# How the 24 wide matmuls beside each quarter of a scan turn are dealt over that quarter's bursts

## The chip, the cores and the metric

The kernel is one program that runs on the eight NeuronCores of one Trainium2 chip at once. The metric is the device time in microseconds (us) of the slowest core. Each core has TensorE (PE in the profile, with its weight loads as PEld), VectorE (DVE), ScalarE (ACT), GpSimd (POOL) and SyncE (SP), which here only issues DMAs and waits. Data lies in SBUF, and TensorE's products go to PSUM.

## What is computed

The reference is one layer of a streaming encoder, for a prompt of 2048 rows and a group of 32 rows that continues a cached stream. Both have 1024 columns and share all weights, in float32. Cut to what matters here:

```
mod   = silu(c) @ w_ada + b_ada                      # 6 vectors of 1024 (shifts, scales, gates)
proj  = (rmsnorm(x) * (1 + sc1) + sh1) @ w_in        # 1792 RWKV columns, 1536 attention columns, 2048 gates
# RWKV-7, 8 heads of 64; the state S (64 x 64 per head) runs over all rows in order
xs    = p + (p_prev - p) * mu
S_t   = S_{t-1} (diag(w_t) - kk_t^T (a_t * kk_t)) + v_t^T k_t ;   o_t = S_t r_t
y_r   = (groupnorm(o) + bonus) * g
y_a   = attention of each chunk of 64 rows to itself and the 8 chunks before it
x    += g1 * ((sig(gate_r) * (y_r @ w_br_r) + sig(gate_a) * (y_a @ w_br_a)) @ w_out)
x    += g2 * (relu(h2 @ w_ff1)^2 @ w_ff2)            # h2: normed and modulated x, 4096 hidden columns
y     = rmsnorm(x)
```

The outputs also hold the last state, the last projected row and the newest keys and values of both groups.

## The kernel before

Each core computes its own part of the rows. The state depends on every row before, so a core runs the scan over its whole window of 16 blocks of 128 prompt rows, then over the 32 rows of the second group. The stages follow one another: modulation, first norm and a first part of the input projection (0 to 291 us), the scan (291 to 1061 us), then attention, merge and the MLP (to the end).

**The scan.** `build_rwkv` runs turns 1 to 16, a turn being 128 rows as two halves (chunks) of 64, and a 17th for the 32 rows. The heads are worked on in two groups. Within a turn the products, 64x64 each, turn the 128 rows into matrices from which the state advances in two steps. They come from `tensor_turn` in fixed order: three helpers, `product`, `turned` and `chunk`, issue one step each, count it in `steps_done`, and signal it. DVE, ACT and POOL copy, mask and add what comes out, each in an order written out by hand (`vector_turn`, `scalar_turn`, `pool_front`). Turns 1 to 14 are lean: their rows belong to other cores, so they form no outputs. They have 54 steps; turns 15 and 16 have 66.

**What runs beside it.** After each group of steps `go_on_beside` (in `tensor_turn`) issues some matmuls of a block that has nothing to do with the turn: `BesideScan` computes 41 blocks of the rest of the input projection. One block is a weight tile times rows, in 24 passes (`PASSES`, 3 x 8: the product is split in high and low parts, h_hi x w_hi, h_lo x w_hi, h_hi x w_lo, for 8 pieces of the sum), each one wide matmul of 128x400 or 128x288 into one PSUM bank. A turn is cut in four quarters by its step count (`QUARTERS`, for turns 15 and 16 `OWN_QUARTERS`), and a quarter takes at most one block. Turns 1 to 9 and 14 to 16 have three blocks each, in quarters 1 to 3, turns 10 to 13 four. The last 11 blocks are of another kind (`modulation_products`, L788): three weight tiles of `w_ada` times a two-column vector, 8 passes a tile, each of two matmuls that the profile counts as four. They stand in the last two quarters of turn 13 and in turns 14 to 16. All passes of a block that one call issues are here called a burst. At the end of a quarter the block is complete.

**What is fed and drained.** The weight tile is loaded by DMA, rounded by ACT (`make_hi`, w_hi, L735), and its rest formed by POOL (`make_lo`, w_lo, L740). Rounding of the next tile follows on ACT after the copy out of the last block of a tile (`take`). On POOL, the first operations of the next turn's front, `kk` and `kk_squares` (L1012), follow the w_lo of quarter 3. The modulation tiles rotate through three buffers (two of `w_raw`, one of `proj_mixed`); `load_ada` on SP loads one when the products of the tile that lay there are done. The last projected row is stored to `out_p_shift` by SP in `store_state` (L1579).

**The end of a turn, quarter 3.** For each half, TensorE forms state x kap (names `RH`), adds up `R` and `SA` by two more products, and gives the advance of the state; DVE adds it for one head group (L1416, `Sa`: one input in PSUM, one in SBUF) and multiplies the state by its decay (L1419, `S`: both inputs in SBUF), then the same for the other group. The second half's first product, and the next turn, need that state.

The functions that the change touches, with those that call them:

Of the kernel before, what the change touches and what calls it, by code (L numbers as in the profile page):

```python
# [137 lines left out]
PASSES = 3 * KD  # L138
# [772 lines left out]

QUARTERS = (14, 28, 38, 54)
OWN_QUARTERS = (18, 32, 42, 66)
BURST_AT = (8, 0, 0, 0)


def lean(turn):
    return turn < OWN_TURN
# [12 lines left out]
class Rwkv:  # L931
# [230 lines left out]
    def tensor_turn(self, pe, turn, chunks=CH, beside=None):  # L1162
# [11 lines left out]
        steps_done, entered = [0], set()  # L1174

        quarters = QUARTERS if lean(turn) else OWN_QUARTERS

        def go_on_beside():

            if not beside:  # L1180
                return
            quarter = next(q for q, end in enumerate(quarters) if steps_done[0] <= end)
            first = quarters[quarter - 1] if quarter else 0
            at = steps_done[0] - first
            block = beside.block(turn, quarter)
            if block is None:
                return
            if quarter not in entered:
                entered.add(quarter)
                if quarter == 1:  # L1190
                    self.dve_f.wait(pe, "z", turn + 1)
                if quarter == 3:
                    self.act_f.wait(pe, "g", turn + 1)
            beside.products(pe, block, at if at <= BURST_AT[quarter] else PASSES - quarters[quarter] + steps_done[0])

        def product(bank, s, lhs, rhs, step, g, cs=range(chunks)):
            for j, jj, t, h in each(g, cs):
# [23 lines left out]
        for g in GROUPS_R:  # L1221
            v.wait(pe, ("Sa", CH - 1, g), turn - 1)
            product(x, 0, bh, kap, ("gb", g), g)
            product(x, 1, kap, bh, ("gl", g), g)
        go_on_beside()
        self.dve_f.wait(pe, "kh", turn)
        for g in GROUPS_R:
            a.wait(pe, ("Oa", CH - 1, g), turn - 1)
            turned(y, 0, xs, 8, ("V", g), g)
            turned(y, 1, kh, 0, ("KtT", g), g)  # L1230
        go_on_beside()
        if ahead:
            self.tensor_front(pe, turn + 1, "ss")
        for g in GROUPS_R:
            a.wait(pe, ("Kt", g), turn)
            product(y, 0, kh, kap, ("gk", g), g)
        go_on_beside()
        if not lean(turn):
            for g in GROUPS_R:
# [1236 lines left out]
```

How the kernel before makes its waits and increments, by code:

```python
    def wait(self, eng, step, turn):  # L109
        if turn >= 1 and self.value[turn, step]:
            eng.wait_ge(self.sem, self.value[turn, step])
# [93 lines left out]
    def make_rows(self, pe, s):  # L205
        pe.wait_ge(self.loaded[s], 16)
        for q, rows in enumerate(QUARTER_ROWS):
            mm = pe.matmul(self.ps[0][rows, :], self.k.sil[:, :, s], self.w[:, s % self.NW, q * 512:(q + 1) * 512], start=(s == 0), stop=(s == KD - 1))
        self.rows_s.done(mm, "rows", s + 1)
# [6 lines left out]
    def turn(self, pe):  # L216
        pe.wait_ge(self.kept, 4)
        for j in range(16):
            mm = pe.transpose(self.ps[1][:, 2 * j:2 * j + 2], self.rows[:, j * P:(j + 1) * P], self.k.ident[0:2, 0:2])
        mm.then_inc(self.turned, 1)
# [91 lines left out]
        def load_x(eng, t):  # L312
            _, par, tok, n = tiles[t]
            xn_s.wait(eng, "xn", t - 1)
            if t - 2 >= OWN_TILE0:
                eng.wait_ge(raw_turned, t - 2 - OWN_TILE0 + 1)
            src = k.x_window[t * P:(t + 1) * P, :] if n == P else k.x_sample
            eng.dma_start(xt[0:n, par, :], src).then_inc(x_loaded[par], 16)
# [1 line left out]
        def load_w(eng, n):  # L320
            if n >= 2:
                eng.wait_ge(w_lo_made, n - 1)
            else:
                m.rows_s.wait(eng, "rows", m.NW)
            rt = MIXED[n][0]
            eng.dma_start(w_raw[:, n % 2], w_src[:, :, rt * P:(rt + 1) * P]).then_inc(w_loaded[n % 2], 16)
# [676 lines left out]
    def wait_rows(self, eng, turn):  # L1003
        eng.wait_ge(self.rows_loaded[turn % 2], 16 * ((turn + 1) // 2))
        if turn == LAST:
```

## Time and profile before

| | |
|---|---|
| median of 3 runs | 1472.33 us (1471.89 to 1573.94) |
| profiled execution | 1470.23 us; span of the slowest core (core 1) 1468.3 us |
| spans of the eight cores | 1451.4 to 1468.3 us |
| PE busy, share of the span | 1307.8 us, 89% |
| DVE, ACT, POOL busy | 728.9, 512.0, 324.0 us |
| wide matmuls beside the scan (L763) | 3 x 328 = 984 |

The span is the time from the first to the last instruction of one core. The profiled execution's own time is 1.9 us above its span; the median of the runs is 2.1 us above the profiled execution. Busy time is summed by engine, and matmuls overlap their predecessors by part of their length, so the rate of matmuls is read from the distance of their starts. Where an engine idled before an instruction, the timeline gives in brackets how long, and what ended it. Names without their buffer numbers are those of the program: `wkv_x` and `wkv_y` are the banks into which the scan's products go, `wkv_front` the banks of the blocks beside it, `h_hi_late` and `h_lo_late` the rows, `state` the RWKV state, `kap` and `decays` what stands beside it.

### The profile page before, as it was taken

What the parts mean: (1) busy time and instruction counts of PE and PEld (TensorE: products, weight loads), DVE (VectorE), ACT (ScalarE), POOL (GpSimd) and SP (SyncE); (2) the same over time, 40 slices, a digit from 0 to 9 for tenths busy, and PEclk for the clock granted to TensorE, in tenths of its full rate; (3) what the DMA queues carried; (4) which work ended last, traced back from release to release, by engine and by line L of the source; (5) the groups of instructions that cost most, each with busy time, mean ns of one, the idle gap of its engine ahead of it and who ended that gap; (6) DMA issues with size and microseconds to landing.
All of it is one profiled execution on the core that took longest, in us unless ns stands there. A gap on an engine that the chain in (4) does not pass through costs nothing. (4 is left out here: it accounts for less than half of the span.)

```text
span 1468.3 us, 43894 instructions; the slowest of 8 cores (1451.4 to 1468.3 us)
## 1 busy us (share of the span) xinstructions
PE 1307.8 (89%) x19617; PEld 1182.6 (81%) x19617; DVE 728.9 (50%) x1626; ACT 512.0 (35%) x1130; POOL 324.0 (22%) x295
## 2 busy tenths in 40 slices
PE   3699999899999999999999999986636785999997
PEld 0688999889888889888889888875624685999996
DVE  0564534456454444544444344453537664666564
ACT  1753621133233333332333223322215633544433
POOL 2000001144244434333443223221103101000001
PEclk8699999999999999999999999998767897999998
DMA  8552241122132212122222245322183434555550
GB/s 282 155 155 90 76 118 45 46 71 61 47 76 62 58 43 74 45 69 67 61 59 62 59 119 157 96 82 46 13 237 104 136 105 115 153 163 162 167 160 33
DMA packets 203271, 144.31 MB, mean 98 GB/s; under 512 B 14038, under 2 KB 193604, under 8 KB 202060
## 3 DMA queue, kind: packets, MB, share of 16 engines
q1 hardware_dynamic: 159484, 109.36, 26.2%
q10 hardware_dynamic: 43600, 32.14, 7.8%
q8 instruction: 155, 2.54, 0.7%
q14 instruction: 32, 0.26, 0.1%
HBM read 119.14 MB, written 22.35 MB: 96 GB/s over the span
## 5 line engine op out<-in xcount | busy, mean ns | idle before, releaser
L763 PE MATMUL wkv_front<-h_hi_late,w_hi 128*128 128x400 f32 (+1 forms) x328 | 113.2, 345 | 0.0
L763 PE MATMUL wkv_front<-h_hi_late,w_lo 128*128 128x400 f32 (+1 forms) x328 | 110.9, 338 | 0.0
L763 PE MATMUL wkv_front<-h_lo_late,w_hi 128*128 128x400 f32 (+1 forms) x328 | 110.5, 337 | 0.0
L740 POOL TENSOR_TENSOR w_lo<-w_raw,w_hi 128x1024 fp32r<-128x1024 f32 x33 | 78.9, 2391 | 128.3 <-ACT w_hi L735 119.7
L2297 DVE TENSOR_TENSOR ff_lo<-ff_raw,ff_hi 128x1024 fp32r<-128x1024 f32 x64 | 78.4, 1226 | 41.8 <-ACT ff_hi L2246 41.8
L2007 PE MATMUL ff_ps<-h_hi,ff_hi 128*128 128x288 f32 x256 | 78.3, 306 | 13.6 <-DVE h_lo L2313 13.6
L2246 ACT ACTIVATE ff_hi<-ff_raw 128x1024 fp32r<-128x1024 f32 x64 | 67.6, 1056 | 55.7 <-PE ff_ps L2007 48.9
L2007 PE MATMUL proj_ps<-h_hi_late,h_hi_early 128*128 128x400 f32 (+1 forms) x216 | 78.3, 363 | 0.0
L2007 PE MATMUL proj_ps<-h_lo_late,h_hi_early 128*128 128x400 f32 (+1 forms) x216 | 77.9, 361 | 0.0
L2007 PE MATMUL proj_ps<-h_hi_late,h_lo_early 128*128 128x400 f32 (+1 forms) x216 | 77.7, 360 | 0.0
L2007 PE MATMUL ff_ps<-hidden_hi,ff_hi 128*128 128x288 f32 x256 | 76.5, 299 | 0.6 <-DVE ff_lo L2297 0.6
L2007 PE MATMUL ff_ps<-h_lo,ff_hi 128*128 128x288 f32 x256 | 76.7, 300 | 0.0
L2007 PE MATMUL ff_ps<-h_hi,ff_lo 128*128 128x288 f32 x256 | 76.6, 299 | 0.0
L2007 PE MATMUL ff_ps<-hidden_lo,ff_hi 128*128 128x288 f32 x256 | 75.5, 295 | 0.0
L2007 PE MATMUL ff_ps<-hidden_hi,ff_lo 128*128 128x288 f32 x256 | 75.3, 294 | 0.0
L1530 POOL TENSOR_TENSOR wkv_sum<-wkv_YT,two_identities 128x256 f32<-128x256 f32 x34 | 29.7, 874 | 197.6 <-DVE wkv_YT L1344 197.6
L763 PEld LDWEIGHTS wkv_front<-h_hi_late,w_hi 128*128 128x128 f32 x328 | 61.5, 188 | 5.2
L533 ACT ACTIVATE rows_room<-proj_ps 128x384 f32<-128x384 f32 (+2 forms) x45 | 23.5, 522 | 119.9 <-PE proj_ps L2007 119.8
L763 PEld LDWEIGHTS wkv_front<-h_hi_late,w_lo 128*128 128x128 f32 x328 | 61.6, 188 | 3.9
L763 PEld LDWEIGHTS wkv_front<-h_lo_late,w_hi 128*128 128x128 f32 x328 | 61.7, 188 | 3.5
L1416 DVE TENSOR_TENSOR state<-wkv_x,state 128x128 f32<-128x128 f32 x66 | 18.9, 287 | 86.8 <-PE wkv_x L1214 86.8
L2007 PEld LDWEIGHTS ff_ps<-h_hi,ff_hi 128*128 128x128 f32 x256 | 49.2, 192 | 15.4 <-DVE ff_lo L2297 14.3
(355 smaller groups left out, 3600.5 us busy)
## 6 DMA issues: line engine op xcount, KB each, us to landing
ff_raw<-in_w_ff SPq DMA_DIRECT2D x64, 512.0 KB, 4.1
w_raw<-in_w_in ACTq DMA_DIRECT2D x30, 512.0 KB, 4.9
w_raw<-in_w_ada SPq DMA_DIRECT2D x22, 512.0 KB, 5.6
ada_w<-in_w_ada SPq DMA_DIRECT2D x8, 1024.0 KB, 15.0
x_rows<-in_x_window SPq DMA_DIRECT2D x16, 512.0 KB, 4.8
rows_mixed<-keep_proj SPq DMA_DIRECT2D x14, 576.0 KB, 5.6
w_raw<-in_w_in SPq DMA_DIRECT2D x12, 512.0 KB, 7.0
proj_mixed<-in_w_ada SPq DMA_DIRECT2D x10, 512.0 KB, 4.5
```

The lines of the kernel that those rows point to most:

```text
L533: act.activation(unmixed[:, g % 2, 0:width], ps[g % 2][:, 0:width], ACT.Copy).then_inc(taken, 1)
L740: pool.tensor_tensor(self.lo[:, n % 2], self.raw[:, n % 2], self.hi[:, n % 2].bitcast(F32), ALU.subtract).then_inc(self.lo_made, 1)
L763: mm = pe.matmul(self.bank(g)[:, 0:w], weights[:, n % 2, kk, :], h[:, kk, :], start=(kk == 0 and j == 0), stop=last)
L1416: op(dve.tensor_tensor(S, self.slot_chunk(self.x[g], 0, c), S, ALU.add), ("Sa", c, g))
L1530: o.done(pool.tensor_tensor(self.mine(out, g), self.mine(x, g), bcm(k.ii[:, :], 2 * CH), ALU.add), (name, g), turn)
L2007: mm = pe.matmul(out, w(i), x(kt), start=(first and i == 0 and j == 0), stop=(last and i == n - 1 and j == 2))
L2246: hi_s.done(act.activation(whi[:, u % 2], raw[:, u % NRAW], ACT.Copy), u, 1)
L2297: lo_s.done(dve.tensor_tensor(wlo[:, u % 2], raw[:, u % NRAW], whi[:, u % 2].bitcast(F32), ALU.subtract), u, 1)
```

## The change

The argument that `go_on_beside` passes to `products` is how many of the block's 24 passes shall be done by then. Before, it was the number of steps done in the quarter as long as that is at most `BURST_AT`, and otherwise the 24 passes less the steps still to come, so that the first call of quarters 1 to 3 brought most of them and each later one as many as there were steps since. Now it is 24 times the share of the quarter's steps done, rounded up. `BURST_AT` is gone, and lines below 914 move up by one.

```diff
--- before.py
+++ after.py
@@ -911,7 +911,6 @@
 
 QUARTERS = (14, 28, 38, 54)
 OWN_QUARTERS = (18, 32, 42, 66)
-BURST_AT = (8, 0, 0, 0)
 
 
 def lean(turn):
@@ -1191,7 +1190,7 @@
                     self.dve_f.wait(pe, "z", turn + 1)
                 if quarter == 3:
                     self.act_f.wait(pe, "g", turn + 1)
-            beside.products(pe, block, at if at <= BURST_AT[quarter] else PASSES - quarters[quarter] + steps_done[0])
+            beside.products(pe, block, -(-PASSES * at // (quarters[quarter] - first)))
 
         def product(bank, s, lhs, rhs, step, g, cs=range(chunks)):
             for j, jj, t, h in each(g, cs):
```


The wide matmuls in each burst of a quarter:

| quarter | before | now |
|---|---|---|
| 0 (turns 10 to 13 alone) | 4, 4, 12, 4 | 7, 7, 4, 6 |
| 1 (lean turns) | 14, 6, 4 | 7, 11, 6 |
| 2 (lean turns) | 18, 4, 2 | 10, 10, 4 |
| 3 (lean turns) | 10, 2, 2, 2, 2, 2, 2, 2 | 3, 3, 3, 3, 3, 3, 3, 3 |
| 3 (turns 15, 16) | 2, 2, 4, 4, 2, 2, 4, 4 | the same |

The number of bursts, the blocks, their order and all other matmuls stay. On DVE, ACT, POOL and SP no instruction is added or moved against the others of its engine.

**TensorE, start of quarter 3 of turn 6**, where the first half of the state is advanced (`state,kap` is the product RH, `wkv_RH,wkv_XT` the next). Before:

```order
L1214 MATMUL wkv_x<-state,kap_2838 64x64 x8
L763 MATMUL wkv_front<-h_hi_late,w_hi 128x288
L763 MATMUL wkv_front<-h_lo_late,w_hi 128x288
L763 MATMUL wkv_front<-h_hi_late,w_lo 128x288
L763 MATMUL wkv_front<-h_hi_late,w_hi 128x288
L763 MATMUL wkv_front<-h_lo_late,w_hi 128x288
L763 MATMUL wkv_front<-h_hi_late,w_lo 128x288
L763 MATMUL wkv_front<-h_hi_late,w_hi 128x288
L763 MATMUL wkv_front<-h_lo_late,w_hi 128x288
L763 MATMUL wkv_front<-h_hi_late,w_lo 128x288
L763 MATMUL wkv_front<-h_hi_late,w_hi 128x288
L1214 MATMUL wkv_y<-wkv_RH,wkv_XT 64x64 x8
```

Now:

```order
L1213 MATMUL wkv_x<-state,kap_2838 64x64 x8
L763 MATMUL wkv_front<-h_hi_late,w_hi 128x288
L763 MATMUL wkv_front<-h_lo_late,w_hi 128x288
L763 MATMUL wkv_front<-h_hi_late,w_lo 128x288
L1213 MATMUL wkv_y<-wkv_RH,wkv_XT 64x64 x8
L763 MATMUL wkv_front<-h_hi_late,w_hi 128x288
L763 MATMUL wkv_front<-h_lo_late,w_hi 128x288
L763 MATMUL wkv_front<-h_hi_late,w_lo 128x288
L1213 MATMUL wkv_y<-wkv_R_2834,wkv_QT 64x64 x8
L763 MATMUL wkv_front<-h_hi_late,w_hi 128x288
L763 MATMUL wkv_front<-h_lo_late,w_hi 128x288
L763 MATMUL wkv_front<-h_hi_late,w_lo 128x288
```

Seven of the ten wide matmuls of the first burst have moved behind the products that follow; each later burst has three where it had two.

**TensorE, quarter 2 of turn 16**, a modulation block (`w_raw` and `proj_mixed` hold its tiles, four rows of the profile to a pass). Before:

```order
L1199 MATMUL wkv_x<-wkv_Y,wkv_YT 64x64 x8
L1199 MATMUL wkv_y<-wkv_YT,wkv_Y 64x64 x8
L788 MATMUL wkv_front<-w_raw,silu_c 2x64 x32
L788 MATMUL wkv_front<-proj_mixed,silu_c 2x64 x4
L1199 MATMUL wkv_x<-wkv_power_2824,wkv_power_turned 64x64 x8
L1199 MATMUL wkv_y<-wkv_sum_2826,wkv_power_2824 64x64 x8
L1199 MATMUL wkv_x<-wkv_power_2824,wkv_power_turned 64x64 x8
L1199 MATMUL wkv_y<-wkv_sum_2826,wkv_power_2824 64x64 x8
L788 MATMUL wkv_front<-proj_mixed,silu_c 2x64 x8
L1199 MATMUL wkv_x<-wkv_sum_2827,wkv_power_2825 64x64 x16
L788 MATMUL wkv_front<-proj_mixed,silu_c 2x64 x4
L1145 MATMUL wkv_front<-r_k,pair_ones 128x512
```

Now:

```order
L1198 MATMUL wkv_x<-wkv_Y,wkv_YT 64x64 x8
L1198 MATMUL wkv_y<-wkv_YT,wkv_Y 64x64 x8
L788 MATMUL wkv_front<-w_raw,silu_c 2x64 x20
L1198 MATMUL wkv_x<-wkv_power_2824,wkv_power_turned 64x64 x8
L1198 MATMUL wkv_y<-wkv_sum_2826,wkv_power_2824 64x64 x8
L1198 MATMUL wkv_x<-wkv_power_2824,wkv_power_turned 64x64 x8
L1198 MATMUL wkv_y<-wkv_sum_2826,wkv_power_2824 64x64 x8
L788 MATMUL wkv_front<-w_raw,silu_c 2x64 x12
L788 MATMUL wkv_front<-proj_mixed,silu_c 2x64 x8
L1198 MATMUL wkv_x<-wkv_sum_2827,wkv_power_2825 64x64 x16
L788 MATMUL wkv_front<-proj_mixed,silu_c 2x64 x8
L1144 MATMUL wkv_front<-r_k,pair_ones 128x512
```

Before, the first burst of the quarter ended with the second tile's first use; now it stops after 20 of the first tile's 32, and the second tile starts one burst later.

## Rows read from the trace of the kernel before

**Rows 1.** the cores: us from first to last instruction, mean granted clock

```profile
core 1: 1468.3 us, clock 0.938
core 2: 1463.4 us, clock 0.941
```

**Rows 2.** core 1: window, us, busy PE PEld DVE ACT POOL, clock, DMA, GB/s

```profile
291.00:819.00 528.00, 522.43 (x10654) 466.04 (x10652) 255.85 (x575) 176.24 (x430) 208.94 (x153) 1.00 0.23 63
819.00:1061.00 242.00, 207.99 (x5180) 187.27 (x5175) 110.38 (x265) 63.41 (x184) 54.33 (x51) 0.92 0.32 80
867.00:872.00 5.00, 5.00 (x104) 4.67 (x103) 2.30 (x8) 0.64 (x2) 0.79 (x2) 0.58 0.38 108
1002.00:1006.00 4.00, 3.71 (x68) 3.49 (x70) 0.42 (x1) 0.70 (x2) 0.00 (x0) 0.50 0.62 103
```

**Rows 3.** waits of PE in 291:819: total us, times, longest us

```profile
PE wkv_x L1214 <- DVE state L1419: 2.7, 6, 0.5
PE wkv_x L1199 <- DVE wkv_sum L1341: 1.3, 2, 0.7
```

**Rows 4.** timeline of PE, turn 6: start us, length us, instruction

```profile
531.67 0.34 PE L763 MATMUL wkv_front<-h_lo_late,w_hi 128*128 128x400 f32 x1
534.58 0.34 PE L763 MATMUL wkv_front<-h_hi_late,w_lo 128*128 128x400 f32 x1
540.26 0.29 PE L763 MATMUL wkv_front<-h_lo_late,w_hi 128*128 128x288 f32 x1
541.34 0.29 PE L763 MATMUL wkv_front<-h_hi_late,w_hi 128*128 128x288 f32 x1
```

**Rows 5.** timeline of all engines, end of turn 6

```profile
543.88 1.04 POOL L1012 TENSOR_TENSOR kk<-rows_mixed,channel_vectors 128x512 f32<-128x512 f32 x1
544.79 0.29 DVE L1419 TENSOR_TENSOR state<-state,decays 128x128 f32<-128x128 f32 x1
545.00 1.04 POOL L1012 TENSOR_TENSOR kk_squares<-kk 128x512 f32<-128x512 f32 x1
545.32 0.87 DVE L1419 TENSOR_TENSOR state<-state,decays 128x128 f32<-128x128 f32 x1
546.25 0.45 PE L1214 MATMUL wkv_x<-state,kap 64*64 64x64 f32 x8 [0.52 <-DVE state L1419]
```

**Rows 6.** the same at the end of turn 7

```profile
586.28 1.04 POOL L1012 TENSOR_TENSOR kk_squares<-kk 128x512 f32<-128x512 f32 x1
586.86 0.62 DVE L1419 TENSOR_TENSOR state<-state,decays 128x128 f32<-128x128 f32 x1
```

**Rows 7.** the same at the end of turn 2

```profile
374.88 1.04 POOL L1012 TENSOR_TENSOR kk_squares<-kk 128x512 f32<-128x512 f32 x1
375.86 0.29 DVE L1419 TENSOR_TENSOR state<-state,decays 128x128 f32<-128x128 f32 x1
```

**Rows 8.** timeline of PE in turn 2

```profile
368.16 1.05 PE L1199 MATMUL wkv_x<-wkv_sum,wkv_power 64*64 64x64 f32 x29 [0.65 <-DVE wkv_sum L1341]
```

**Rows 9.** timeline, turn 6, quarter 2: a DVE sum and its product

```profile
518.52 0.42 DVE L1341 TENSOR_TENSOR wkv_sum<-wkv_y,wkv_sum 128x256 f32<-128x256 f32 x1 [0.66 <-PE wkv_y L1199]
521.17 0.68 PE L1199 MATMUL wkv_x<-wkv_sum,wkv_power 64*64 64x64 f32 x16
```

**Rows 10.** timeline of ACT, turn 6, start of quarter 3

```profile
540.43 1.06 ACT L735 ACTIVATE w_hi<-w_raw 128x1024 fp32r<-128x1024 f32 x1 [0.40 <-ACT proj_out L835]
542.05 0.51 ACT L1471 ACTIVATE wkv_R<-wkv_y 128x128 f32<-128x128 f32 x2 [0.56 <-PE wkv_y L1214]
```

**Rows 11.** timeline of DVE, end of turn 14

```profile
907.75 1.17 DVE L1419 TENSOR_TENSOR state<-state,decays 128x128 f32<-128x128 f32 x1
```

**Rows 12.** waits of 990:1004 on the slowest core

```profile
PE wkv_front L788 <- DMA proj_mixed<-in_w_ada: 7.2, 1, 7.2
```

**Rows 13.** timeline of SP (its DMA issues) in 985:1006

```profile
995.97 9.05 SPq L1579 DMA_DIRECT2D out_p_shift<-mask_le  x1
```

**Rows 14.** DMA issues of core 2 in 985:1010: count, KB each, us to landing

```profile
w_raw<-in_w_ada SPq DMA_DIRECT2D x2, 512.0 KB, 16.7
```


## The prediction

> **What bounds the kernel now.** First the cores: the slowest one is core 1, 4.9 us ahead of the next [rows 1], so its trace is the one to read. Then busy time by stretch. From 291 to 819 us, in the scan, TensorE is busy 522.43 of 528.00 us at the full granted clock; the rest of the scan, turns 14 to 17, has it busy 207.99 of 242.00 us at 0.92 [rows 2]. So in the first stretch DVE, ACT and POOL can cost nothing until they keep TensorE waiting, and there is no idle time of more than 5.6 us that a better deal of matmuls could fill. Third, the waits of TensorE in that stretch: six for the state's decay on DVE, 2.7 us in all, and two for a sum on DVE, 1.3 us [rows 3]. These waits are what a new deal can move. Last, the timelines at the places where bursts grow or shrink.
>
> **The dealing by itself costs nothing.** Within a burst one wide matmul follows the other at a fixed distance: 16 intervals in 534.58 - 531.67 us, 0.182 us each at 400 columns, and 8 in 541.34 - 540.26 us, 0.135 us each at 288 [rows 4]. The number of wide matmuls and the number of bursts stay, so TensorE's own work stays. A burst that shrinks brings what follows earlier, one that grows brings it later; the end of a quarter moves only by waits.
>
> **Where bursts shrink, is the wait behind them still covered?** In quarter 1 of turn 6 the first burst goes from 14 to 7, so the product at 521.17 comes 7 x 0.182 = 1.27 us earlier, at 519.90; DVE's sum ends at 518.52 + 0.42 = 518.94 [rows 9]. Covered, with 0.96 us left. At the start of quarter 3 the first burst loses 7: `wkv_R`'s copy on ACT could begin at 542.05 - 7 x 0.135 = 541.10, but ACT rounds a weight tile until 540.43 + 1.06 = 541.49 [rows 10]. The copy's first half is then done about 541.8, and its product comes at about that time. I take 0 and keep up to 0.1 us in each of six turns as the bound. In quarter 0 of turns 10 to 13 and elsewhere a burst loses at most 8, 1.5 us; I take these as covered by the same pattern (bound +0.2 us a turn).
>
> **The exception, turns 1 and 2.** There TensorE already waits for DVE's sum in quarter 2, 0.65 us [rows 8], 1.3 in both [rows 3]. The bursts before it hold 18 + 4 = 22 wide matmuls before and 10 + 10 = 20 now. DVE sets that time, so the two that are no longer ahead come after it: +2 x 0.182 = 0.36 us a turn, **+0.7 us**.
>
> **The main term, the state's decay.** In quarter 3 the first half's state now has 9 wide matmuls ahead of it instead of 14. Its product comes 5 x 0.135 = 0.67 us earlier (0.91 at 400 columns), while POOL's `kk` and `kk_squares` stay, since they follow the end of quarter 2. Why this matters stands in rows 5: DVE's decay takes 0.29 us where it is free (544.79), and 0.87 us, until 546.19, where it was issued inside `kk_squares`, which ends at 545.00 + 1.04 = 546.04. So it ends 0.15 us after POOL's operation. `kk` runs from 543.88 to 544.92, and the first decay would now be issued at 544.12, inside it; the second, 0.53 us behind the first [rows 5], comes inside `kk_squares` whether the first is held or not. Its end stays at 546.19, and so does TensorE's product at 546.25, now with a longer wait than 0.52 us. But 12 of 24 wide matmuls stand behind it now, where 8 did. The turn ends 4 x 0.135 = 0.54 us later. Turns 3, 5, 6, 8, 11 and 12 have this shape: **+3.2 us**.
>
> The Trainium skill, page "SBUF — State Buffer", section "Who interferes with whom", calls this port pair "an exclusive lock": a DVE instruction with two SBUF inputs contends with a GpSimd instruction that reads SBUF, and the later one is fully blocked. The same page, section "A bandwidth-pool intuition that's wrong (but worth ruling out)", has the blocked one start about 0.115 us after the other's end; its whole 0.29 us would then follow, and each pinned turn would cost some 0.25 us more than by the row, an estimate of +2 us on the sum. I go by the row's 0.15 us.
>
> The other turns of the lean kind:
> - Turns 1 and 2 (400 columns): the first decay, at 375.86 and free, comes 0.91 us earlier, at 374.95, just inside `kk_squares` (374.88 to 375.92) [rows 7]. Held until 376.07, it pins the second, 0.53 us behind, to about 376.60; free, that one ended 0.53 us after 375.86 + 0.29, at 376.68. So 0.08 us are gained where 4 x 0.182 = 0.73 are added: +0.65 each, **+1.3 us**. If both slip in ahead of `kk_squares`, it is about 0 to +0.15.
> - Turns 7 and 10: the first decay is held already, 0.62 us, until 587.48, and the second ends 0.53 later, at 588.01 [rows 6]. 0.91 us earlier the first lands at the end of `kk` and the second inside `kk_squares`, which ends at 587.32: 587.47. -0.54 + 0.73, **+0.4 us** for both.
> - Turns 4, 9 and 13: no tile is split on POOL at that point, so `kk` and `kk_squares` are long done and nothing is held: 0.
> - Turn 14: `kk` waited for a DMA, and the first decay is held 1.17 us already [rows 11]. Coming earlier, both are held by the operation before: 1.04 us gained, the operations' distance, against 4 passes of 0.16 us: **-0.4 us**, +-0.7, since the DMA sets it.
> - Turns 15 and 16: quarter 3 is dealt as before.
>
> **The tail.** In the modulation blocks the first burst ends before the first tile does, so the second tile's use and the load into the freed buffer move by one burst, some 3 us. On the slowest core one such load is what TensorE waited for, 7.2 us [rows 12], with the clock at 0.50 in the 4 us behind it [rows 2], 2.0 us more. On core 2 two loads took a median 16.7 us to land [rows 14], in the stretch in which SP's issue of `out_p_shift` takes 9.05 us [rows 13]. Which tile stands behind it now I cannot tell. I take 0, with the bounds -5 (the 9.2 us go, and the slowest core is then another, 4.9 us below [rows 1]) and +6 (core 1 meets a second load as late as its first, 7.2 us, of which one more burst covers about 1).
>
> **Sum:** 0.7 + 3.2 + 1.3 + 0.4 - 0.4 = +5.2 us. Against the profiled execution, 1470.23 us, this gives 1475.4; the median of the runs is 2.1 us above it: **1477 us**. By the bounds of its small terms (-1.2 for turns 1 and 2, -0.7 and +0.7 for turn 14, +0.6 and +0.8 for the covered waits, half a us of chance in the tail) the forecast's own range is 1473 to 1482.
>
> **Rivals.**
> - *B, nothing is pinned.* If the decays run in spite of POOL (POOL's operation is the one that waits), the six waits of 2.7 us go and only the +0.7 of turns 1 and 2 is left: -2.0 us, 1470. For it: the decay at 375.86 took 0.29 us though `kk_squares` had 0.06 us to go [rows 7]. Against it: 0.87, 0.62 and 1.17 us in rows 5, 6 and 11.
> - *C, the tail gives back.* The scan is 5.2 us longer on every core, but the load that TensorE waited 7.2 us for is not late: the slowest core loses up to 4.9 us to the level of the next: 1472.3 + 5.2 - 4.9, about 1473.
> - *D, the tail gets worse.* The second tile's load falls behind the slow store on SP, as a load of core 2 does: 3 to 6 us more, 1480 to 1483.
> - *E, slower by over 2%: the clock.* After the 2.98 us stall before 867 us the granted clock was 0.58 in the 5 us that follow [rows 2], between the levels of 2.4 and 1.2 GHz: 2.1 us lost each time. If the longer waits in quarter 3, about 1 us instead of 0.5, did this twice in a turn over 14 turns, as each half has its waits, it would be 28 x 2.1 = 59 us, 1536; with one fall in each of the eight pinned turns, +17 us, 1494, which is still within 2%. It decides from waits that bring the clock down; against it speaks 1.00 over the whole stretch, its eight waits of 0.5 to 0.7 us included. The Trainium skill, page "TensorE: Matmul & The Clock Gate", section "HAM oscillation — how this bites in real kernels", tells of such a fall in every round of a loop whose matmuls wait for DMA; the waits here are shorter than those.
> - *F, the change does nothing*: the order of TensorE's instructions did change, so this is left out.
>
> **How the numbers follow.** Chances: the forecast 0.55, B 0.17, C 0.12, D 0.12, E 0.04, of which a third is the large form. The range must hold 8 in 10: it takes in B's 1470 and most of D: 1470 to 1483. 2% is 29 us, about what a measurement can tell here from no change; only E's large form passes it. Faster by over 2%: there is no more than 5.6 us of idle time in the first stretch, so 0.01. Slower: 0.02. Same: 0.97.
>
> **What the profile after would show.** Right: at the end of quarter 3 of turns 3, 5, 6, 8, 11 and 12 both decays are long (0.8 to 1 us), the one wait of TensorE on them is about 1 us, and its total in the same stretch rises from 2.7 to some 8 or 9 us; turn 6 takes 0.5 us longer; the wait for the sum rises from 1.3 to 2.0 us. Wrong: `kk_squares` longer than 1.04 us and decays of 0.29 us (B), a wait on `wkv_power_turned`, `wkv_R` or `wkv_SA` that I took as covered, a granted clock under 1.00 between 291 and 819 us (E), or `kk` no longer tied to the end of quarter 2.

## The result: 6 us slower, and where they are

The changed kernel takes 1476.43 us (median of 20 runs), the kernel before 1470.24 (20 runs beside them). The ratio is 1.0041, with a 95% interval of 1.0028 to 1.0054: 6.0 us longer, 4.1 to 7.9. The forecast was 5.2 us more (1477 us, range 1470 to 1483).

In the profiled execution of the changed kernel the cores of the first die ran at a lower clock than the others, so core 5 is read here; in the table below, its means for turns 16 and 17 would be 65 and 29 us over the four cores of the other die. The views answer to those of before; the lines of the changed kernel are one lower.

Waits of TensorE in 291:819 (us in total, times, longest), which answers to [rows 3]:

```profile
PE wkv_x L1213 <- DVE state L1418: 6.9, 16, 0.7
PE wkv_x L1198 <- DVE wkv_sum L1340: 2.0, 2, 1.0
```

Before, these were 2.7 us in 6 waits and 1.3 in 2, on core 5 too. TensorE's busy time on core 5 in the same stretch falls by 5.0 us, as much as the listed waits rise (4.9); the clock stays at 1.00 (window, length, then busy us by engine, clock, DMA; first before, then changed):

```profile
291.00:819.00 528.00, 523.80 (x10694) 467.46 (x10692) 257.68 (x581) 175.69 (x430) 209.18 (x155) 1.00 0.22 63
291.00:819.00 528.00, 518.77 (x10584) 462.39 (x10580) 262.88 (x571) 173.66 (x428) 208.43 (x153) 1.00 0.22 62
```

The timeline at the end of turn 6, which answers to [rows 5]:

```profile
545.93 1.04 POOL L1011 TENSOR_TENSOR kk<-rows_mixed,channel_vectors 128x512 f32<-128x512 f32 x1
546.16 0.95 DVE L1418 TENSOR_TENSOR state<-state,decays 128x128 f32<-128x128 f32 x1
547.05 1.04 POOL L1011 TENSOR_TENSOR kk_squares<-kk 128x512 f32<-128x512 f32 x1
547.17 0.45 PE L1213 MATMUL wkv_x<-state,kap 64*64 64x64 f32 x8 [0.31 <-DVE state L1418]
547.35 0.88 DVE L1418 TENSOR_TENSOR state<-state,decays 128x128 f32<-128x128 f32 x1
548.29 0.45 PE L1213 MATMUL wkv_x<-state,kap 64*64 64x64 f32 x8 [0.67 <-DVE state L1418]
```

Both decays are long now. The first was issued at 546.16, inside `kk` (to 546.97), and ends at 547.11; the second was issued inside `kk_squares` (to 548.09) and ends at 548.23. Each is free 0.14 us after POOL's operation ends. TensorE waits twice (0.31 and 0.67 us) where it waited once (0.52 in [rows 5]).

Since the scan's turns are the same work on each of the eight cores, their lengths can be compared closely. A turn is taken here from its first products (of `kap` and `bh`) to those of the next, and the shortest of the eight cores stands for it, since chance stalls only lengthen. In us, worked out from the traces (the last two columns are means over the cores, of turn 16 and of turn 17 up to its state; counted from the very first of those matmuls, turns 1, 16 and 17 come out about 0.35, 0.5 and 1.4 us longer in every kernel alike, and the other columns the same):

| kernel | 1 | 2 | 3 | 4 | 6 | 7 | 12 | sum 2 to 12 | turn 16 | turn 17 |
|---|---|---|---|---|---|---|---|---|---|---|
| before | 45.49 | 44.54 | 42.05 | 42.65 | 43.33 | 41.80 | 47.33 | 479.2 | 61.5 | 29.0 |
| changed | 46.45 | 45.53 | 42.58 | 42.61 | 43.87 | 42.00 | 47.86 | 483.7 | 64.3 | 30.0 |
| e1_q3_old | 45.89 | 44.91 | 42.07 | 42.66 | 43.36 | 41.81 | 47.35 | 479.7 | 61.9 | 26.8 |
| e2_q3_only | 46.20 | 45.15 | 42.57 | 42.62 | 43.86 | 41.99 | 47.85 | 483.3 | 62.1 | 27.7 |
| e3_kk_after_state | 45.81 | 44.84 | 41.42 | 42.61 | 42.63 | 41.42 | 46.69 | 474.8 | 62.4 | 28.0 |
| e4_mod_old | 46.49 | 45.53 | 42.58 | 42.61 | 43.88 | 42.01 | 47.86 | 483.7 | 62.4 | 27.5 |
| e5_before_kk_after | 45.48 | 44.53 | 41.52 | 42.65 | 42.76 | 41.47 | 46.81 | 475.4 | 61.7 | 27.4 |
| e6_kk_at_state | 46.85 | 45.91 | 42.63 | 43.68 | 43.88 | 42.49 | 47.90 | 487.4 | 62.3 | 28.1 |
| e7_kk_q2_first | 45.25 | 44.32 | 41.54 | 42.65 | 42.75 | 41.46 | 46.82 | 475.2 | 62.2 | 27.5 |
| e8_shift_later | 45.43 | 44.52 | 42.06 | 42.65 | 43.33 | 41.80 | 47.33 | 479.2 | 53.2 | 28.3 |
| e9_shift_rows | 45.45 | 44.53 | 42.06 | 42.65 | 43.33 | 41.80 | 47.33 | 479.2 | 53.4 | 19.6 |
| e11_after_shift_rows | 46.74 | 45.53 | 42.58 | 42.61 | 43.88 | 42.02 | 47.86 | 483.7 | 54.0 | 19.6 |
| e10_best | 45.17 | 44.26 | 41.38 | 42.62 | 42.61 | 41.40 | 46.68 | 474.1 | 53.2 | 19.6 |

Turns 1 to 12 hold 0.96 + 4.5 = 5.5 us of the 6.0. Turns 13 to 17 differ between the cores of one run by several us, so a difference of one or two there says nothing by one profile.

### The profile page after: what moved, and what is told of

It is laid out like the page before. It is cut to its first block and busy times, and to the rows that moved or that the text cites. A ratio compares the mean times of both kernels' runs of the same rounds, so it can differ in the third digit from the quotient of the medians.

```text
span 1490.3 us, 43894 instructions; the slowest of 8 cores (1461.6 to 1490.3 us)
## 1 busy us (share of the span) xinstructions
PE 1320.9 (89%) x19617; PEld 1193.5 (80%) x19617; DVE 739.3 (50%) x1626; ACT 509.9 (34%) x1130; POOL 323.6 (22%) x295
## 5 line engine op out<-in xcount | busy, mean ns | idle before, releaser
L763 PE MATMUL wkv_front<-h_hi_late,w_hi 128*128 128x400 f32 (+1 forms) x328 | 120.0, 366 | 0.0
L763 PE MATMUL wkv_front<-h_hi_late,w_lo 128*128 128x400 f32 (+1 forms) x328 | 106.5, 325 | 0.0
L2006 PE MATMUL proj_ps<-h_hi_late,h_hi_early 128*128 128x400 f32 (+1 forms) x216 | 81.3, 376 | 0.0
L763 PEld LDWEIGHTS wkv_front<-h_hi_late,w_lo 128*128 128x128 f32 x328 | 61.7, 188 | 1.1
L2006 PEld LDWEIGHTS ff_ps<-h_hi,ff_hi 128*128 128x128 f32 x256 | 48.8, 191 | 15.9 <-DVE ff_lo L2296 14.5
## 6 DMA issues: line engine op xcount, KB each, us to landing
ada_w<-in_w_ada SPq DMA_DIRECT2D x8, 1024.0 KB, 14.5
```

The lines of the kernel that those rows point to most:

```text
L763: mm = pe.matmul(self.bank(g)[:, 0:w], weights[:, n % 2, kk, :], h[:, kk, :], start=(kk == 0 and j == 0), stop=last)
L2006: mm = pe.matmul(out, w(i), x(kt), start=(first and i == 0 and j == 0), stop=(last and i == n - 1 and j == 2))
```

## The experiments

All ratios are to the kernel before, run beside each, with the 95% interval.

**e1_q3_old and e2_q3_only: which quarter costs?** The one keeps the old deal in quarter 3, the other has the even deal only there:

```diff
-            beside.products(pe, block, -(-PASSES * at // (quarters[quarter] - first)))
+            beside.products(pe, block, (at if at <= (8, 0, 0, 0)[quarter] else PASSES - quarters[quarter] + steps_done[0]) if quarter == 3 else -(-PASSES * at // (quarters[quarter] - first)))
```

(e2 has `if quarter < 3` in its place.)

> The changed kernel with quarter 3 dealt as before (10, 2, 2, ...), quarters 0 to 2 evenly. Theory (the decays of the state on DVE are held by POOL's kk and kk_squares because the state's product comes 5 wide matmuls earlier): turns 3 to 12 take as long as before (turn 3 42.06 us, turn 6 43.34, turn 12 47.33), six waits for the decay of 2.7 us in all in 291:819, and only turns 1 and 2 are longer, 0.36 us each; the total is 0.7 us over the kernel before, ratio about 1.0005, plus what the modulation blocks cost. Rival (uneven bursts of quarters 1 and 2 were what covered DVE and ACT): most of the 6 us stays, turn 6 about 43.9 us.

> Quarter 3 dealt evenly, quarters 0 to 2 as before, modulation blocks of quarters 1 and 2 too. Theory: turn 2 is 0.65 us longer than before (45.2), turn 3 0.53, turn 6 0.54, turn 7 0.2; 16 waits for the decay of 6.9 us in all; in all +4.5 us, ratio about 1.003, and the wait for the sum stays at 1.3 us. Rival: the turns are as before, the ratio 1.000.

Measured: e1 1.0006 (0.9986 to 1.0027), e2 1.0016 (0.9993 to 1.0039). TensorE's waits for the decay in 291:819, core 5, in e1 and in e2:

```profile
PE wkv_x L1213 <- DVE state L1418: 2.8, 6, 0.5
PE wkv_x L1213 <- DVE state L1418: 6.8, 16, 0.7
```

Those for the sum are 2.0 us in e1 and 1.3 in e2, so each kernel has one part of the change and not the other. The totals are too coarse to tell the two apart, the turns are not: e1 has turns 3 to 12 of the kernel before within 0.03 us and turn 2 0.37 us longer; e2 has them of the changed kernel and turn 2 0.61 longer. Over turns 2 to 12, e1 adds 0.5 us and e2 4.1, together the 4.5 of the change but for rounding. So nine tenths lie in quarter 3, and the bursts of quarters 1 and 2 cost only where DVE's sum was late, in turns 1 and 2.

**e3_kk_after_state: is it POOL?** The even deal, with one wait more on POOL:

```diff
         if turn > 1:
+            v.wait(pool, ("S", 0, 1), turn - 1)
             front("kk")
```

> The changed kernel, where POOL forms kk and kk_squares of the next front only after the decay of the first half of the state (one wait more on POOL). Theory: no decay runs beside a POOL operation any more, all of them take 0.29 us, TensorE's waits for them go (6.9 us in 291:819), and also those that the kernel before had: turn 3 about 41.6 us, turn 6 about 42.9, in all 2.0 us under the kernel before, ratio 0.9985, as only the 0.7 us of turns 1 and 2 and the modulation blocks are left. Rival (the state's product waits since its own chain of products and copies lies closer together now, POOL has nothing to do with it): the turns stay as long as in the changed kernel, turn 3 42.6 us, turn 6 43.9, ratio 1.004.

Measured: 0.9973 (0.9951 to 0.9996). Timeline of core 5, end of turn 6:

```profile
543.14 0.29 DVE L1418 TENSOR_TENSOR state<-state,decays 128x128 f32<-128x128 f32 x1
543.67 0.29 DVE L1418 TENSOR_TENSOR state<-state,decays 128x128 f32<-128x128 f32 x1
544.04 1.04 POOL L1011 TENSOR_TENSOR kk<-rows_mixed,channel_vectors 128x512 f32<-128x512 f32 x1 [1.09 <-DVE state L1418]
544.72 0.91 DVE L1065 TENSOR_TENSOR kh<-k,inverse_decays 128x512 f32<-128x512 f32 x1
545.16 1.37 POOL L1011 TENSOR_TENSOR kk_squares<-kk 128x512 f32<-128x512 f32 x1
```

Both decays take 0.29 us, and no wait of TensorE on them is left in the scan. The engines still meet, a little later: `kh` takes 0.91 us instead of 0.68, and `kk_squares`, issued while `kh` ran, 1.37 instead of 1.04. There nobody waits for either. Turn 3 falls to 41.42 us, which is 0.63 under the kernel before and more than the expected 0.46; e5 below divides the difference between a collision that cost more than the one wait listed for it (0.53) and a small gain of the even deal (0.10). The theory stands, and the rival of a chain that lies too close falls, as the products are in the same places as in the changed kernel.

**e5_before_kk_after: has the even deal a gain of its own?** The same wait on the kernel before, with its old deal.

> The kernel before with its own dealing, where POOL forms kk and kk_squares only after the decay of the first half of the state. Theory (dealing costs nothing by itself, the collision with POOL does all): from turn 3 on each turn is as long as in the changed kernel with the same wait (turn 3 41.43 us, turn 6 42.66, turn 7 41.42, turn 12 46.70), turn 2 is 44.5, as the wait for the sum is back at 0.65; turns 2 to 12 take 4.8 us less than before, ratio 0.997. Rival (an even deal has a gain of its own which the collision only hid): turns 3 to 12 are longer here than with the even deal.

Measured: 0.9969 (0.9939 to 0.9999). Turn 2 is 44.53, as expected. Turns 3 and 12 are 41.52 and 46.81, where the even deal has 41.42 and 46.69, and turn 4 is 0.04 longer. So the rival has a small part: free of POOL, the even deal gains 0.10 to 0.13 us in a turn of 288 columns. The product that needs the new state, in turn 3, core 5, of e5:

```profile
415.43 0.82 PE L1214 MATMUL wkv_x<-state,kap 64*64 64x64 f32 x16
415.46 0.29 DVE L1419 TENSOR_TENSOR state<-state,decays 128x128 f32<-128x128 f32 x1
```

and of e3:

```profile
418.30 0.69 PE L1213 MATMUL wkv_x<-state,kap 64*64 64x64 f32 x16
```

In e5 the second decay ends at 415.75, 0.32 us after the product has begun, and the product's second half waits for it: 0.82 us instead of 0.69. Two wide matmuls of 288 columns do not quite cover DVE's four operations, three do. Such short waits inside a group of matmuls are in no line of the waits.

**e6_kk_at_state: the collision put where there was none.** In the changed kernel POOL's `kk` waits for the state's product, `p.wait(pool, ("S", 0, 0), turn - 1)` in the place of e3's line.

> The changed kernel, where POOL's kk and kk_squares wait for the product of the first half's state, so that they start together with DVE's first addition to it in every turn. Theory: every turn gets the collision that turns 3, 5, 6, 8, 11 and 12 have: turns 4 and 9, which had none, go from 42.61 to some 43.8 us, turn 7 from 42.02 to 42.6, turn 2 from 45.55 to 46.0, turn 3 stays at 42.6 and turn 6 at 43.9; the total is 4 to 5 us over the changed kernel, ratio to before 1.007. Rival (the position among the wide matmuls decides, POOL does not): no turn changes.

Measured: 1.0074 (1.0043 to 1.0105). Timeline of core 5, end of turn 4:

```profile
463.69 1.04 POOL L1011 TENSOR_TENSOR kk<-rows_mixed,channel_vectors 128x512 f32<-128x512 f32 x1 [6.25 <-PE wkv_x L1213]
463.97 0.91 DVE L1418 TENSOR_TENSOR state<-state,decays 128x128 f32<-128x128 f32 x1
464.81 1.04 POOL L1011 TENSOR_TENSOR kk_squares<-kk 128x512 f32<-128x512 f32 x1
465.11 0.88 DVE L1418 TENSOR_TENSOR state<-state,decays 128x128 f32<-128x128 f32 x1
466.05 0.45 PE L1213 MATMUL wkv_x<-state,kap 64*64 64x64 f32 x8 [0.67 <-DVE state L1418]
```

Turn 4 went from 42.61 to 43.68 (43.8 expected), turn 7 from 42.00 to 42.49 (42.6), turn 2 from 45.53 to 45.91 (46.0), and turns 3, 6 and 12 stayed within 0.05. One collision of both decays costs a turn 1.1 us against none. That POOL starts later does not cost it by itself: in e3 `kk` starts later still, and turn 4 takes 42.61 us.

**e4_mod_old: the modulation blocks.** The changed kernel with the old deal for `block >= len(beside.blocks)`.

> The changed kernel with the 11 modulation blocks dealt as before. Theory: turns 1 to 12 as in the changed kernel; turns 14 to 16 as in the kernel before. If the later start of the second tile costs something, turn 16 is some 2 to 3 us shorter than in the changed kernel (64.3 us there as the mean of the cores, 61.6 before), ratio about 1.002 to 1.003; if it costs nothing, ratio 1.004 as in the changed kernel.

Measured: 1.0038 (1.0019 to 1.0058), turn 16 at 62.4 +- 1.1 us (mean and standard error over the cores) against 64.3 +- 0.9 in the changed kernel and 61.5 +- 0.9 before. Its ratio against the changed kernel's 1.0041 leaves 0.4 us for the deal of these blocks, with more than 3 us of uncertainty to either side. That can't tell a price from chance; e9 and e11 narrow it, without the store described below.

**e7_kk_q2_first: the late sum of turns 1 and 2.** On e5, quarter 2 of these turns dealt 22, 2, 0.

> The kernel before with kk after the state, and in turns 1 and 2 quarter 2 dealt 22, 2, 0 instead of 18, 4, 2. Theory: the two wide matmuls more ahead of the late sum fill its wait: from 0.65 to 0.3 us in each of the two turns, turn 2 44.15 us; ratio to before 0.9965. Rival (the sum is late because it waits for TensorE's earlier products): turn 2 stays at 44.5.

Measured: 0.9959 (0.9918 to 1.0000); turn 2 44.32 (44.15 expected), so 0.21 us gained of 0.36. The products behind the sum, core 5:

```profile
367.18 1.15 PE L1199 MATMUL wkv_x<-wkv_sum,wkv_power 64*64 64x64 f32 x32 [0.26 <-DVE wkv_sum L1341]
368.37 0.92 PE L1214 MATMUL wkv_x<-state,kap 64*64 64x64 f32 x16
```

The wait fell by 0.4 us a turn, 0.65 to 0.26. But no wide matmul is left between this product and the next, which takes 0.92 us instead of 0.68: part of the wait has only moved on.

**e8_shift_later: the store of 4-byte packets.** Both stores of the last projected rows moved into and behind turn 17 of the kernel before.

> The kernel before, where the two stores of the last projected rows (packets of 4 bytes, 9 us of SP) are issued only in turn 17 and after it. Theory (that store delays the loads of modulation tiles and with them the end of turn 16): TensorE's waits for w_raw and proj_mixed in turn 16 (7.2, 2.5, 3.5 us on three of the cores) go, turn 16 is 60 us or less in the mean instead of 61.6, ratio 0.998 to 0.999. Rival (the loads are late by chance, or by each other): turn 16 stays at 60 to 63 us with waits of this size, ratio 1.000.

Measured: 1.0039 (1.0004 to 1.0074), slower where a gain was expected, and yet turn 16 fell from 61.5 to 53.2 us, below all that was expected. The part behind the scan grew from 406.7 to 420.1 us. A wait of SyncE at the end of the scan, and one of TensorE where attention begins, core 1 (14.5 us in the kernel before):

```profile
SPq L1627 <- DMA out_s_shift<-mask_le: 11.4, 1, 11.4
PE v_ps L1744 <- DMA vT<-keep_proj: 26.5, 1, 26.5
```

This is a wait that the edit made. The second store is now the last but one DMA of the scan's block, and SP waits for it to land before it leaves the block (`state_stored`, 64) and issues the load of `vT`. Issued at 1054.26, the store landed 13 us later. SP waited for it on all eight cores, 9.9 to 15.1 us; in the kernel before it did not have to. The load itself is no slower: 10.4 us from issue to landing, 10.1 before. So e8 shows what the first store costs turn 16, and not that it costs as much wherever it is put. Turn 17 has one such store beside it in both kernels, the second before and the first in e8, and takes about as long (29.0 and 28.3 us).

**e9_shift_rows and e11_after_shift_rows: the store gone.** Turned on TensorE first, and stored in rows of 512 bytes, on the kernel before (e9) and on the changed one (e11):

```diff
-        sp.dma_start(shift.rearrange("(r p) -> p r", p=P), self.k.last[:, :, turn - LAST + 1], ...)
+            for w in range(2):
+                mm = pe.transpose(self.f[1][0:RT, w * P:(w + 1) * P], self.k.last[:, :, w], ident[:, :])
+            mm.then_inc(self.state_turned, 1)
...
+                dve.tensor_copy(self.state_rows_in[0:RT, 0:2 * P], self.f[1][0:RT, 0:2 * P]).then_inc(self.state_kept, 1)
...
+                    sp.dma_start(out.rearrange("(r p) -> r p", p=P), w.state_rows_in[0:RT, at * P:(at + 1) * P]).then_inc(w.state_stored, 16)
```

With the store out of turn 16, DVE's and SP's waits for `state_stored` in turn 17 ask for 16 instead of 32; DVE's stands behind the last decay, where turn 17 is no longer counted.

> The kernel before, where the last projected rows of both groups are turned by two small transposes on TensorE in turn 17 and stored as 2 x 14 packets of 512 bytes, instead of 2 x 1792 packets of 4 bytes. Theory (the packets of 4 bytes hold up what else TensorE needs in turn 16): turn 16 takes 53.2 us as in e8_shift_later instead of 61.5, and the part behind the scan does not get the 13 us longer that e8 showed there, since the slow store is gone and not only moved: 8 us less in all, ratio 0.9945. Rival (e8's turn 16 was shorter only because SP was later with something else): turn 16 stays near 61 us.

> The changed kernel with the same two transposed stores. Theory: the change itself costs turns 1 to 12 some 5 to 6 us and nothing in turns 13 to 16: turn 16 at 53.2 us here too, the whole 5 to 6 us longer than e9_shift_rows, ratio to before 0.998. If the later second tile of the modulation blocks has a price of its own, turns 13 to 16 are longer than e9's by it, with the chance part gone.

Measured: e9 0.9868 (0.9832 to 0.9904), e11 0.9921 (0.9896 to 0.9946). Turn 16 is at 53.4 and 54.0 us and turn 17 falls from 29.0 to 19.6 in both, on each of the eight cores alike: the slow store cost about 17 us in two turns, twice what I had expected. A part of that is TensorE's clock behind the stalls: in turn 17 the granted clock was 0.71 to 0.85 on the eight cores before and 0.90 to 0.97 in e9.

What the store held up is less clear. SP's issue of it took 9.05 us on core 1 [rows 13] and 7.4 on core 6, but only 0.6 to 2.5 us on the other six cores, and turn 16 was longer there too: on core 0, with an issue of 0.58 us, it took 62.8 us, and 52.4 in e9 (counted from its very first product). So a busy SP is not the whole of it.

With that gone, turn 16 can be read: 53.4 +- 0.3 in e9, 54.0 +- 0.3 in e11, and turns 13 to 16 together 197.5 and 198.8 us. If the modulation deal has a price, it is some 1 us, and it doesn't stand clear of the scatter. By the medians e11 is 7.8 us longer than e9 (1453.60 and 1445.82), of which 5.8 lie in turns 1 to 12 (1.3 and 4.5); the rest is in that scatter.

**e10_best: all that gained**, on the kernel before: e3's wait, quarter 3 even, 22, 2, 0 in quarter 2 of turns 1 and 2, the store of e9.

> All that gained, on the kernel before: kk after the state's first half, quarter 3 dealt evenly, quarter 2 of turns 1 and 2 dealt 22, 2, 0, the transposed store. Turns 2 to 12 as e5 (475.5 us) less 0.1 us in each of the 288-column turns and 0.2 in turn 2, 474.7; turn 16 at 53.2; in all 13 us less than before, ratio 0.991. Rival (the parts cover one another): not under the better of its parts, 0.9945.

Measured: 1438.79 us, ratio 0.9823 (0.9786 to 0.9860), beside 1464.29 for the kernel before; 0.991 was expected, with the store taken at 8 us. Turns 2 to 12 take 474.1 us, which is 5.1 less than before, and what is left of TensorE's idle time in this stretch is under 1 us (slowest core, as above):

```profile
291.00:819.00 528.00, 527.33 (x10792) 472.31 (x10790) 260.53 (x584) 176.34 (x435) 214.55 (x156) 1.00 0.22 63
```

By the ratios it beats the kernel before by 26 us and the changed one, which did not run beside it, by some 31; 19 of the 26 come from the store (e9), which has nothing to do with the change.

## Why the prediction was right, and the steps that missed

- **The main term, +3.2 us, as forecast.** Turns 3, 6 and 12 grew by 0.53, 0.54 and 0.53 us, where 0.54 was worked out from the second decay's end staying fixed while 4 wide matmuls moved behind it. e3 and e6 show that POOL's operations are the cause. The released decay ends 0.14 to 0.15 us behind POOL's operation, as in [rows 5], and the first decay is issued 0.23 us behind the start of `kk`, where 0.24 had been worked out.
- **The other turns, as forecast.** Turn 7 +0.20 (0.2), turn 2 +0.99 (0.65 + 0.36), its two parts apart in e2 (+0.61) and e1 (+0.37); turn 1 +0.96 (1.01). In turns 2 and 7 the decays are held as forecast too: 1.12 us and 0.29 (the first pinned, the second free) and 0.44 and 0.88 us (core 5). Together the terms of turns 1 to 12 are 5.6 us, and 5.5 was measured; the other 0.5 of the 6.0 us lies within the noise of the runs.
- **By the Trainium skill or by the row.** DVE is held while POOL reads, and POOL while DVE does (`kk_squares` in e3). The Trainium skill, "SBUF — State Buffer", section "Who interferes with whom", says that a DVE instruction with two SBUF inputs contends with a GpSimd instruction that reads SBUF, and that the order of issue decides which of them is held; both agree with these traces. What the Trainium skill, same page, section "A bandwidth-pool intuition that's wrong (but worth ruling out)", puts at about 0.115 us is the time behind a DVE copy after which GpSimd can write descriptors; laid on the decays, as in the prediction, it would have made each pinned turn 0.25 us longer. 0.53 was measured, so the row decides. The row's 0.15 us is no constant either; it holds for an operation of 0.29 us: in e3 `kh` (0.68 us when free) ended 0.55 us behind `kk`, and `kk_squares` (1.04) 0.90 us behind `kh`. In all three cases the held operation ends 0.13 to 0.15 us earlier than its free length behind the other's end (434 decays, 105 `kh` and 205 `kk_squares` in the traces of before, changed, e3, e6 and e10).
- **"The dealing by itself costs nothing" was not quite so.** It gains 0.10 to 0.13 us in a turn of 288 columns and 0.04 in one of 400, seen in e3 against e5. With the collision in place the first part is hidden.
- **The waits to be seen after.** I had named one wait of about 1 us in each pinned turn, 8 to 9 us in all. The size of that wait was right, 0.9 us in turns 3, 5, 8, 11 and 12 and 0.98 in turn 6, in two parts, since the first half of the product starts and waits on its own. The total was too high: turns 7 and 10 have 0.39 us each and turns 1 and 2 0.33, which with the six makes the 6.9 us. Rival B was priced from that view too: taking the collision out of the kernel before gives 0.52 us in turn 3 (e5), not the 0.46 of its one listed wait, and the held first decay of turns 7 and 10, which no wait shows, another 0.33 us each: 3.8 us over turns 2 to 12 instead of 2.7.
- **Turn 14, -0.4 +- 0.7**: 45.2 before, 44.7 changed, in means with an error of 0.5 to 0.7. Open. Its price of 0.16 us a pass stands in no row; on core 5 the passes of a burst in turn 14 are 0.11 us apart, with which the forecast would have been -0.6.
- **The tail.** I took 0, and nothing clear was found. But I put the 7.2 us wait [rows 12] down to chance and order, and asked only which load stood behind the store. The 4-byte store was the cause: with it out of turn 16 (e8, e9, e11) no core waits over 1 us for a modulation tile there, and without either of the two stores turns 16 and 17 are 17 us shorter. That both kernels have it is why the sum still held.
- **Rival B** fell with the first decay of turn 6 (0.95 us), **E** with the clock of 1.00 in 291:819 in spite of 18 waits; **C** and **D** are about the tail with the store in place. There e4 shows no price of the later second tile, but with 3 us of uncertainty it excludes neither at its small end; without the store, e9 and e11 leave about 1 us.

## What to carry to other kernels

In this kernel, moving work of the saturated engine cost nothing in itself; ask instead which operations on other engines change their distance to each other. Here a product that came about 0.65 us earlier put DVE's operations with two SBUF inputs under POOL's, and one wait on POOL, which had time, gave back more than the change had cost. And where one engine issues the same work on many cores, compare turn by turn: differences of 0.05 us are seen there, where the runs as a whole have 2 or 3 us of noise.

## What the runs showed of the hardware

- With a store of 1792 packets of 4 bytes beside it, turn 16 took 57.9 to 64.9 us on the eight cores, and without it 52.4 to 55.1 (e9; both from the very first product); a second such store cost turn 17 another 9 us. SP's issue of it took 0.6 to 9.1 us from core to core. As 14 packets of 512 bytes, behind a transpose and outside these turns, it costs nothing that is seen.
- TensorE's "issue" waits in turn 16 (1.3 to 5.3 us in sum, on every core before) went with the store too: up to 0.6 us a core in e8, 1.1 on one core and none on the others in e9, up to 2.2 in e11. That instructions come late behind such packets would fit this, but it was not measured by itself.
- Of two operations of DVE and POOL that met, the later one ended 0.13 to 0.15 us short of its own free length behind the end of the earlier one, for lengths of 0.29, 0.68 and 1.04 us.
